# Deferring the input's 1/rms, squaring token rows on ScalarE, and leaving all weight remainders of the first two stages to VectorE

## The chip, the cores and the metric

One Trainium2 chip, 8 cores. Each core computes 128 of the 1024 output frames from its own copy of everything that it needs; the cores exchange nothing. The metric is the device time in microseconds (us) of the slowest core.

## The reference

Two layers run over 16 learned meta tokens and 1024 frames of width 1024 (depth 2, batch 1):

```
h = h + even_layer(h)    # RMSNorm; [q|k|v|g_sb|u|g_ssm] = x @ w_in;
                         # stick-breaking attention over all earlier tokens (8 heads of 64),
                         # S5 scan of u (32 groups of 16 channels, 64 complex states each),
                         # gates silu(g), gelu, a GLU; one output projection
h = h + odd_layer(h)     # RMSNorm; [q|k|v|gate]; sliding-window attention with sinks; silu gate; projection
rmsnorm(x, g) = x * rsqrt(mean(x*x) + 1e-6) * g
```

Everything is float32. Since rmsnorm multiplies a token by one number r, `(x * r * g) @ w` equals `((x * g) @ w) * r`: the factor can be applied to the products. q and k are normalised per head again after that.

## The kernel before

Matrices are kept with features on the 128 partitions and tokens in the free dimension: 1024 features are 8 blocks, and a core sees 1056 token columns (`LT`), cut into 3 chunks of 352 (`CHUNK`). A float32 product is made of three products of rounded parts: `x = x_hi + x_lo`, `w = w_hi + w_lo`, and hi·hi, hi·lo, lo·hi are summed. So each 128-column tile of a weight matrix (512 KB) goes through a pipeline: SyncE's queue (SP) sends it to one of two staging buffers (`send_tiles`, L195), ScalarE rounds it (`round_tile`, L209), an engine subtracts (`rest_tile`, L216) to get the rest, and TensorE makes 24 matmuls for a 128 x 352 result (`tile_product`, L230). A staging buffer is free for the next tile when the rest is made; a hi/lo slot (three) when its last product is made.

TensorE writes the results into 8 PSUM banks in a fixed order (`order`), used round robin: product n may start when result n-8 was taken out. Each engine runs its list in program order.

The stages matter here, each its own block with all engines meeting at the end:

- `input_stage`: x arrives in six pieces of 176 tokens; ScalarE squares, VectorE adds two halves, TensorE sums over features by a matrix of ones (L592), ScalarE takes the root, VectorE makes the reciprocal (L673) and scales x by gain and 1/rms (L676), ScalarE rounds, GpSimd (POOL) makes the rest x_lo (L449). Then come 12 products for u, 8 for the two gates gs and gb, the transposes w1 (L582), the S5 products v (L620) and z (L632). VectorE alone makes the powers of the S5 transition (a chain of small operations), then `ba` in eight complex products of 256 columns; GpSimd makes `ca` likewise, and half of the tiles' rests. u goes through DRAM to be reordered (`move_u`, 16 DMAs on SP's queue).
- `key_stage`: S5's scan runs on VectorE (a tree over chunks, then 32 short scans) and ends in `vc_done`. TensorE makes the values (`v`, 18 products) and 16 units of keys and queries: product `mm`, then ScalarE squares the result and rounds the squares, GpSimd makes the rest of the squares (L855), TensorE sums each head by `ms` (L908, L909), ScalarE takes the root (L955), VectorE the reciprocal (L1060) and scales (L1062). The keys lie where the scan's states lay, so no key can be stored before `vc_done` (ScalarE, L944). The stage ends with four S5 output products `y` (L889, L892). GpSimd makes the rests of its tiles.
- `attention_stage` and `odd_stage` follow and aren't changed.

Of the kernel before, what the change touches and what calls it, by code (L numbers as in the profile page):

```python
# [21 lines left out]
ALU = mybir.AluOpType  # L22
# [213 lines left out]
def kernel_program(nc, a):  # L236
    ctx = ExitStack()
    with ctx:
# [14 lines left out]
        m.headmean, m.means = always.take("headmean", P, F32R), always.take("means", P)  # L253
# [20 lines left out]
        on_dve = ("u0", "u1", "u2", "gs2", "gs3", "gb0", "gb1", "gb2", "v0")  # L274
        m.lo_by = ["dve" if n in on_dve else "pool" for n in TILES[:NT0]]
# [22 lines left out]
        m.xhi, m.xlo = (xs.take(x, KD * LT, F32R).rearrange("p (k n) -> p k n", k=KD) for x in ("x_hi", "x_lo"))  # L298
        s5_views(m)
# [30 lines left out]
def input_stage(nc, m, a, area):  # L330
# [5 lines left out]
    xr = [place[:, KD * PIECE * i:KD * PIECE * (i + 1)].rearrange("p (k n) -> p k n", k=KD)  # L336
          for place in (m.xring, m.vk1) for i in range(NPIECE // 2)]

    caf = m.ca.rearrange("p r g k c -> p (r g k c)")
    sq = [caf[:, KD * PIECE * i:KD * PIECE * (i + 1)].rearrange("p (k n) -> p k n", k=KD) for i in range(2)]  # L340
    rs = [caf[:, 2 * KD * PIECE + PIECE * i:2 * KD * PIECE + PIECE * (i + 1)] for i in range(2)]

    mixf, vcf, uqf, qf = (m.mix.rearrange("p k n -> p (k n)"), m.vc0,
                          m.uq.rearrange("p g c -> p (g c)"), m.qT.rearrange("p k n -> p (k n)"))
    GG = G2 * GC
    t4 = [mixf[:, GG * i:GG * (i + 1)] for i in range(3)] + [qf[:, 2 * GG:3 * GG]]
    pt = [vcf[:, GG * i:GG * (i + 1)] for i in range(3)] + [uqf[:, 0:GG]]
# [4 lines left out]
    small = [m.vk0[:, G * NCH + G2 * i:G * NCH + G2 * (i + 1)] for i in range(13)]  # L352
    dt, zr, zi, er, ei, s1, s2, s3, s4, s5, s8, aneg, _ = small
# [19 lines left out]
    order = [("ms", i) for i in range(4)] + [("u", 0, 0), ("ms", 4), ("u", 1, 0), ("ms", 5), ("u", 2, 0)]  # L373
    order += [("u", t, c) for c in range(1, NCHUNK) for t in range(NU)] + [("u", NU, c) for c in range(NCHUNK)]
    order += [("gs", 0), ("gs", 1)] + [("w1", i) for i in range(8)] + [("gs", 2), ("gs", 3), ("gb", 0)]
    order += [("v", g) for g in range(G2)] + [("gb", 1), ("gb", 2)] + [("z", i) for i in range(4)] + [("gb", 3)]
    for key in order:
        plan.add(key, "roots" if key[0] == "ms" else "act")
# [7 lines left out]
    pool_tiles = [i for i in range(last_tile + 1) if m.lo_by[i] == "pool"]  # L386
    u_parts, z_parts, bb_kept = m.sem("u_parts"), m.sem("z_parts"), m.sem("bb_kept")

    with nc.Block() as block:
        @block.sync  # L390
        def _(sp):
# [4 lines left out]

            piece(0)
            send_tiles(m, sp, 1)
            piece(1)
            piece(2)  # L400
            send_tiles(m, sp, 2)
            piece(3)
            piece(4)
            piece(5)
            send_tiles(m, sp, 3)
# [4 lines left out]
            def move_u(t0, t1):  # L410

                for t in range(t0, t1):
                    sp.wait_ge(u_saved[t], 16)
                for j in range(TC):
                    sp.dma_start(m.uj[GC * j:GC * j + GC, 8 * t0:8 * t1, :],
                                 u_dram[t0:t1].rearrange("t (g c) j s -> j c (t g) s", c=GC)[j]).then_inc(u_moved, 16)

            send_tiles(m, sp, 8)
            move_u(0, NU)
            send_tiles(m, sp, 9)  # L420
            sp.wait_ge(b_used, 1)
            sp.wait_ge(c_copied, 2)
            move_u(NU, 4)
# [4 lines left out]
        def _(pool):  # L428
# [18 lines left out]
            for i in range(NPIECE):  # L447
                pool.wait_ge(x_hi_done, i + 1)
                pool.tensor_tensor(m.xlo[:, :, PIECE * i:PIECE * (i + 1)], xr[i],  # L449
                                   m.xhi[:, :, PIECE * i:PIECE * (i + 1)].bitcast(F32), ALU.subtract).then_inc(x_lo_done, 1)  # L450
            early = 3
            for i in pool_tiles[:early]:
                rest_tile(m, pool, i)

            c = Chain(pool, pool_steps)
            pool.wait_ge(power_ready, 1)
            pool.wait_ge(c_copied, 2)
            cr, ci = m.ca[:, 0, :, 0], m.ca[:, 1, :, 0]
# [1649 lines left out]
```

## Time and profile before

| | |
|---|---|
| time, median of 3 runs | 496.02 us (494.96 to 496.18) |
| the profiled execution | 494.66 us |
| its span, slowest core (3) | 492.9 us (cores: 486.4 to 492.9) |
| busy: PE, DVE, ACT, POOL | 397.2, 364.9, 212.5, 127.6 us |
| input stage, key stage | 0 to 158.84, 158.84 to 299.0 us |
| mean granted TensorE clock, core 3 | 0.917 |

PE is TensorE, PEld its weight loads, DVE VectorE, ACT ScalarE, POOL GpSimd, SPq and ACTq the queues that issue DMAs. L216 is line 216 of the kernel before. "Idle before" is the time that an engine waited just before the instructions of a group, with what ended the wait.

### The profile page before, as it was taken

How to read it: one execution, taken by the hardware profiler on the slowest of the kernel's cores; microseconds unless marked ns; L12 is line 12 of the kernel's file. 1: busy time of each engine (PE TensorE's matmuls, PEld its weight loads, DVE VectorE, ACT ScalarE, POOL GpSimd, SP SyncE). 2: the span in 40 equal slices, each digit the busy share in tenths (PEclk: the TensorE clock that was granted, in tenths of full speed). 3: DMA queues.
4: the chain of work that ended last, by engine and by line, in shares of the span. 5: the costliest groups of instructions: out<-in, count | busy, mean ns of one | idle time of the engine just before them, and what ended most of it. 6: DMA issues, size and time to landing. Idle time of an engine off the chain costs nothing. (4 is left out here: it accounts for less than half of the span.)

```text
span 492.9 us, 7774 instructions; the slowest of 8 cores (486.4 to 492.9 us)
## 1 busy us (share of the span) xinstructions
PE 397.2 (81%) x3033; PEld 360.4 (73%) x3033; DVE 364.9 (74%) x720; ACT 212.5 (43%) x384; POOL 127.6 (26%) x116
## 2 busy tenths in 40 slices
PE   1579999102999999839999996999997778879767
PEld 1469999102998999839999954666687768878557
DVE  2899999999412999958266753599954798988791
ACT  4652343100656022042473432577743446656830
POOL 1243546995042103102583201021200121000000
PEclk9999999755899999959999998699997998989979
DMA  7910049700632522001130004010003846573021
GB/s 210 315 69 18 1 169 159 110 0 5 179 118 52 85 91 85 1 1 44 49 123 1 1 0 172 0 44 2 1 1 116 298 130 235 188 238 106 2 85 44
DMA packets 19236, 43.73 MB, mean 89 GB/s; under 512 B 5360, under 2 KB 9968, under 8 KB 19056
## 3 DMA queue, kind: packets, MB, share of 16 engines
q1 hardware_dynamic: 18624, 41.08, 28.4%
q10 hardware_dynamic: 576, 2.16, 1.4%
q8 instruction: 24, 0.39, 0.3%
q14 instruction: 12, 0.10, 0.1%
HBM read 39.37 MB, written 2.69 MB: 85 GB/s over the span
## 5 line engine op out<-in xcount | busy, mean ns | idle before, releaser
L230 PE MATMUL wide<-x_hi,w_hi_a 128*128 128x352 f32 (+1 forms) x224 | 70.4, 314 | 1.6 <-POOL x_lo L449 1.6
L216 POOL TENSOR_TENSOR w_lo_a<-w_raw_a,w_hi_a 128x1024 fp32r<-128x1024 f32 x18 | 43.5, 2420 | 103.2 <-ACT w_hi_a L209 103.0
L230 PE MATMUL wide<-x_lo,w_hi_a 128*128 128x352 f32 (+1 forms) x224 | 69.8, 311 | 0.0
L230 PE MATMUL wide<-x_hi,w_lo_a 128*128 128x352 f32 (+1 forms) x224 | 69.7, 311 | 0.0
L1060 DVE RECIPROCAL root<-root 128x352 f32<-128x352 f32 (+1 forms) x16 | 34.0, 2126 | 29.7 <-ACT root L955 29.5
L230 PEld LDWEIGHTS wide<-x_hi,w_hi_a 128*128 128x128 f32 x224 | 43.3, 193 | 2.3 <-issue 2.2
L230 PEld LDWEIGHTS wide<-x_lo,w_hi_a 128*128 128x128 f32 x224 | 43.4, 194 | 0.0
L230 PEld LDWEIGHTS wide<-x_hi,w_lo_a 128*128 128x128 f32 x224 | 43.4, 194 | 0.0
L209 ACT ACTIVATE w_hi_a<-w_raw_a 128x1024 fp32r<-128x1024 f32 x32 | 33.5, 1052 | 8.7 <-DMA w_raw_a<-w_even 7.1
L875 PE MATMUL wide<-w_hi_a,x_hi 128*128 128x256 f32 (+1 forms) x96 | 28.1, 293 | 9.8 <-ACT k_or_s L944 9.0
L582 PE MATMUL wide<-ident,k_or_s 128*128 128x128 f32 x24 | 4.7, 374 | 32.8 <-DVEq L739 32.8
L216 DVE TENSOR_TENSOR w_lo_a<-w_raw_a,w_hi_a 128x1024 fp32r<-128x1024 f32 x14 | 17.4, 1250 | 17.5 <-ACT w_hi_a L209 17.3
L1153 PE MATMUL wide<-k_or_s,q_diagonal 128*128 128x512 f32 (+2 forms) x48 | 25.7, 664 | 3.4 <-DVE q_diagonal L1337 3.4
L582 PEld LDWEIGHTS wide<-ident,k_or_s 128*128 128x128 f32 x24 | 4.3, 203 | 33.0 <-DVEq L739 33.0
L855 POOL TENSOR_TENSOR squares_lo<-squares,squares_hi 128x352 fp32r<-128x352 f32 (+1 forms) x16 | 14.1, 884 | 54.1 <-ACT squares_hi L941 50.4
L875 PE MATMUL wide<-w_lo_a,x_hi 128*128 128x256 f32 (+1 forms) x96 | 27.9, 291 | 0.0
L875 PE MATMUL wide<-w_hi_a,x_lo 128*128 128x256 f32 (+1 forms) x96 | 27.7, 288 | 0.0
L592 PE MATMUL wide<-ca,ones 128*128 128x176 f32 x40 | 12.2, 478 | 18.5 <-DVE ca L641 18.5
L1346 DVE TENSOR_TENSOR_SCAN stick<-stick,zero 128x896 f32<-128x896 f32 (+2 forms) x12 | 25.7, 2143 | 0.8 <-ACT stick L1269 0.8
L875 PEld LDWEIGHTS wide<-w_hi_a,x_hi 128*128 128x128 f32 (+1 forms) x96 | 18.4, 191 | 10.3 <-ACT k_or_s L944 9.3
L592 PEld LDWEIGHTS wide<-ca,ones 128*128 128x128 f32 x40 | 10.3, 302 | 19.8 <-issue 10.5
L216 DVE TENSOR_TENSOR w_lo_b<-w_raw_b,w_hi_b 128x1024 fp32r<-128x1024 f32 x16 | 20.3, 1297 | 5.9 <-ACT w_hi_b L209 5.9
(366 smaller groups left out, 1210.7 us busy)
## 6 DMA issues: line engine op xcount, KB each, us to landing
w_raw_a<-w_even SPq DMA_DIRECT2D x24, 512.0 KB, 4.2
w_raw_b<-w_odd SPq DMA_DIRECT2D x12, 512.0 KB, 5.1
w_raw_a<-w_odd SPq DMA_DIRECT2D x6, 512.0 KB, 4.3
w_raw_b<-wo_odd SPq DMA_DIRECT2D x5, 512.0 KB, 4.1
x_ring<-x_cols SPq DMA_DIRECT2D x3, 704.0 KB, 10.4
k_or_s<-x_cols SPq DMA_DIRECT2D x3, 704.0 KB, 14.2
w_raw_a<-wo_even SPq DMA_DIRECT2D x4, 512.0 KB, 7.4
w_raw_b<-wo_even SPq DMA_DIRECT2D x4, 512.0 KB, 10.3
```

The costliest lines, as they stand in the source:

```text
L209: act.activation(m.split[m.split_of[i]][0], m.stage[m.stage_of[i]], ACT.Copy).then_inc(m.w_hi, 1)
L216: eng.tensor_tensor(lo, m.stage[m.stage_of[i]], hi.bitcast(F32), ALU.subtract).then_inc(lo_done(m, i)[0], 1)
L230: ins = nc.tensor.matmul(out, w[:, k], x[:, k, cols], start=(k == 0 and n == 0), stop=(k == KD - 1 and n == 2))
L582: last = nc.tensor.transpose(dst, src, m.ident)
L592: last = nc.tensor.matmul(ring.bank(n)[:, 0:PIECE], m.ones, sq[key[1] % 2][:, k], start=(k == 0), stop=(k == KD // 2 - 1))
L855: pool.tensor_tensor(squares_lo[:, 0:w], squares[u % 2][:, 0:w], squares_hi[u % 2][:, 0:w].bitcast(F32), ALU.subtract).then_inc(sq_split, 1)
L875: last = nc.tensor.matmul(out, x[:, k, cols], w[:, 0:2, k, :], start=(k == 0 and j == 0), stop=(k == KD - 1 and j == 2))
L1060: dve.reciprocal(r, r).then_inc(inverted, 1)
L1153: nc.tensor.matmul(z[:, c], qd[:, i, :], m.kT[:, i // 3, c], start=True, stop=True, skip_group_check=True)
L1346: return dve.tensor_tensor_scan(back, back, zero.broadcast_to((P, n)), first, ALU.mult, ALU.add)
```

## The change

In the input stage x is no longer scaled by 1/rms. ScalarE makes `x_hi` from x times the gain, VectorE makes `x_lo` in one operation from x, gain and `x_hi` (six halves of chunks). The token rows are loaded a second time with tokens on partitions (`x_rows`, nine DMAs of up to 512 KB); ScalarE squares each with a running sum (`rrow`), takes roots three at a time, VectorE inverts and writes them on diagonals, TensorE's ones matrix spreads them over partitions (`ms`, three small matmuls each), and ScalarE keeps the factors in `rinv`. The factor is applied where results leave PSUM, by VectorE (`keep_u`, `scale_gate`, and `keep` for keys and queries) or by ScalarE's scale (values). VectorE makes all rests of the 24 weight tiles of these two stages, and both S5 tensors `ba` and `ca`, in blocks of up to four powers (`turn_inputs`, `turn_outputs`). GpSimd keeps its masks, two memsets, the rests of the squares, and now issues the 16 DMAs of `move_u`. In the key stage the root overwrites the squares, so a unit's squares may be written only when the unit two before is finished.

```diff
-        on_dve = ("u0", "u1", "u2", "gs2", "gs3", "gb0", "gb1", "gb2", "v0")
-        m.lo_by = ["dve" if n in on_dve else "pool" for n in TILES[:NT0]]
+        m.lo_by = ["dve"] * NT0
...
+    order = [("u", 0, 0), ("u", 1, 0), ("u", 0, 1), ("u", 1, 1), ("u", 2, 0), ("ms", 0), ("u", 2, 1), ("u", 0, 2), ("u", 1, 2),
+             ("ms", 1), ("u", 2, 2), ("u", 3, 0), ("ms", 2), ("u", 3, 1), ("u", 3, 2)]
+    order += [("gs", i) for i in range(4)] + [("gb", i) for i in range(4)] + [("w1", i) for i in range(8)]
+    order += [("v", g) for g in range(G2)] + [("z", i) for i in range(4)]
...
+            move_u(0, NU)
+            pool.wait_ge(b_used, 1)
             pool.wait_ge(c_copied, 2)
+            move_u(NU, 4)
...
+            def take_roots(j):
+                v = m.rrow[:, 3 * j:3 * j + 3]
+                act.wait_ge(row_squared, 3 * j + 3)
...
+            def x_low(i):
+                c, h = divmod(i, 2)
+                dve.wait_ge(x_hi_done, i + 1)
+                for k in range(KH):
+                    kk, cols = KH * h + k, slice(CHUNK * c, CHUNK * (c + 1))
+                    ins = dve.scalar_tensor_tensor(m.xlo[:, kk, cols], xr[i][:, k], m.p["ev"][:, kk:kk + 1],
+                                                   m.xhi[:, kk, cols].bitcast(F32), ALU.mult, ALU.subtract)
...
+            gates = [("gs", i) for i in range(4)] + [("gb", i) for i in range(4)]
+            for i, key in enumerate(gates):
+                rest = TILE["gs0"] + 3 + i
+                scale_gate(key)
+                if rest <= TILE["v1"]:
+                    rest_tile(m, dve, rest)
...
+                if i < 3:
+                    turn_outputs(1 + 3 * i, min(3, TC - 3 * i))
...
-    root = [area.take(f"root{i}", CHUNK) for i in range(2)]
+    root = squares
...
                     if u >= 2:
-                        ring.wait_filled(act, index["ms", u - 2])
-                    ring.wait_filled(act, n)
...
+                        act.wait_ge(finished, u - 1)
+                    ring.wait_emptied(act, n)
+                    act.activation(squares[u % 2][:, 0:w], dst, ACT.Square).then_inc(squared, 1)
...
-            for u in range(len(units)):
+            def keep(u):
+                dst, cols, gain = place(u)
+                n = index["mm", u]
+                ring.wait_filled(dve, n)
+                tt(dst, ring.bank(n)[:, 0:cols.stop - cols.start], m.rinv[:, cols], ALU.mult).then_inc(ring.emptied["dve"], 1)
...
+            for u in range(first):
+                keep(u)
+            for u in range(first):
+                finish(u)
+            rests(first - 1)
+            keep(first)
+            rests(first)
+            for u in range(first + 1, len(units)):
+                keep(u)
+                rests(u)
+                finish(u - 1)
+            finish(len(units) - 1)
```

`rests(u)` makes the rests of the tiles that ScalarE rounds after unit u: k1 after unit 2, q0 and q1 after 3, q2 after 5, q3, k2 and k3 after 6, 7 and 8. In the scan k0's rest stands after the tree's first level, v2's and v3's after its last. `finish(u)` is the reciprocal and the scaling of unit u, as before. Units 0 to 5 and 10 to 15 are keys (352 columns), 6 to 9 queries (208).

## Rows read from the trace of the kernel before

**Rows 1.** Windows: from:to, length, busy us (instructions) of PE, PEld, DVE, ACT, POOL; clock, DMA share, GB/s.

```profile
120.53:158.84 38.31, 37.45 (x368) 36.45 (x368) 11.67 (x15) 21.97 (x45) 8.23 (x4) 0.93 0.38 111
158.84:208.00 49.16, 48.96 (x386) 48.56 (x386) 46.42 (x129) 8.33 (x16) 9.85 (x6) 1.00 0.30 68
208.00:217.00 9.00, 0.01 (x1) 0.02 (x1) 8.32 (x46) 0.53 (x2) 0.00 (x0) 0.67 0.00 1
217.00:222.00 5.00, 5.00 (x25) 5.00 (x26) 0.08 (x1) 4.83 (x12) 0.94 (x1) 0.57 0.00 0
222.00:299.00 77.00, 76.25 (x567) 69.07 (x565) 44.68 (x32) 32.18 (x68) 28.83 (x21) 1.00 0.11 35
```

**Rows 2.** Timeline: start us, length us, instruction, count, idle before and its releaser.

```profile
7.98 1.38 ACT L486 ACTIVATE ca<-x_ring 128x1408 f32<-128x1408 f32 x1 [3.69 <-DMA x_ring<-x_cols]
...
30.86 0.63 PE L230 MATMUL wide<-x_hi,w_hi_a 128*128 128x352 f32 x1 [1.56 <-POOL x_lo L449]
...
120.53 1.97 PE L582 MATMUL wide<-ident,k_or_s 128*128 128x128 f32 x8 [32.82 <-DVEq L739]
...
216.99 0.58 PE L875 MATMUL wide<-w_hi_a,x_hi 128*128 128x256 f32 x1 [9.00 <-ACT k_or_s L944]
```

**Rows 3.** Timeline of DVE: two steps of the power chain.

```profile
60.31 0.72 DVE L641 TENSOR_TENSOR v_or_u<-v_or_u 128x16 f32<-128x16 f32 x6
...
61.35 0.73 DVE L641 TENSOR_TENSOR v_or_u<-v_or_u 128x16 f32<-128x16 f32 x6
```

**Rows 4.** Timeline of DVE: one 256-column product beside POOL's work, one after it.

```profile
115.59 0.83 DVE L641 TENSOR_TENSOR qT<-a_powers,k_or_s 128x256 f32<-128x256 f32 x1
...
119.20 0.42 DVE L641 TENSOR_TENSOR qT<-a_powers,k_or_s 128x256 f32<-128x256 f32 x1
```

**Rows 5.** Groups by form, DVE: busy us, mean ns, then idle before.

```profile
L1060 DVE RECIPROCAL root<-root 128x352 f32<-128x352 f32 x12 | 28.2, 2352 | 26.6 <-ACT root L955 26.4
L216 DVE TENSOR_TENSOR w_lo_a<-w_raw_a,w_hi_a 128x1024 fp32r<-128x1024 f32 x14 | 17.4, 1250 | 17.5 <-ACT w_hi_a L209 17.3
L1060 DVE RECIPROCAL root<-root 128x208 f32<-128x208 f32 x4 | 5.8, 1451 | 3.1 <-ACT root L955 3.1
L963 DVE TENSOR_TENSOR s_rows<-k_or_s,a_powers 128x848 f32<-128x848 f32 x4 | 4.0, 1039 | 0.1
```

**Rows 6.** The instructions of line 1062: ns min/median/max, first and last start.

```profile
L1062 DVE SCALAR_TENSOR_TENSOR k_or_s<-k_or_s,params_sb,root x12: 584/585/1865, 224.3 to 290.9; 128x352 f32<-128x352 f32 x12
```

**Rows 7.** Groups by form, POOL, and ACT from 200 to 290 us.

```profile
L216 POOL TENSOR_TENSOR w_lo_a<-w_raw_a,w_hi_a 128x1024 fp32r<-128x1024 f32 x18 | 43.5, 2420 | 103.2 <-ACT w_hi_a L209 103.0
L855 POOL TENSOR_TENSOR squares_lo<-squares,squares_hi 128x352 fp32r<-128x352 f32 x12 | 11.3, 944 | 54.1 <-ACT squares_hi L941 50.4 <-PE wide L909 3.7
...
L209 ACT ACTIVATE w_hi_a<-w_raw_a 128x1024 fp32r<-128x1024 f32 x7 | 7.3, 1051 | 1.7 <-DMA w_raw_a<-w_even 1.7
L955 ACT ACTIVATE root<-wide,eps 128x352 f32<-128x352 f32 x10 | 5.5, 554 | 3.3 <-PE wide L909 2.7 <-DVE k_or_s L1062 0.6
L941 ACT ACTIVATE squares_hi<-squares 128x352 fp32r<-128x352 f32 x11 | 5.5, 498 | 0.3
```

**Rows 8.** DMA issues: count, KB each, median us to landing.

```profile
w_raw_a<-w_even SPq DMA_DIRECT2D x24, 512.0 KB, 4.2
```

**Rows 9.** Windows, columns as in rows 1: transposes, v, z, and a later stretch with gaps.

```profile
121.60:127.50 5.90, 5.90 (x38) 5.90 (x37) 1.32 (x2) 4.56 (x9) 0.00 (x0) 0.65 0.79 160
134.70:142.70 8.00, 7.79 (x130) 7.35 (x129) 1.45 (x2) 5.63 (x17) 2.37 (x1) 1.00 0.48 164
148.10:155.40 7.30, 7.30 (x67) 7.07 (x66) 0.02 (x1) 4.85 (x9) 2.34 (x1) 1.00 0.22 74
...
460.00:470.00 10.00, 6.80 (x37) 4.00 (x35) 7.63 (x16) 8.42 (x19) 0.00 (x0) 1.00 0.00 0
```

**Rows 10.** Line 908 from 265 to 284 us, as rows 6; and the next stage's first DVE row.

```profile
L908 PE MATMUL wide<-squares_hi,headmean x4: 319/324/326, 266.5 to 283.1; 128*128 128x352 f32 x4
...
299.10 0.06 DVE L1324 MEMSET zero<- 128x1 f32 x1 [7.66 <-PEq L833]
```

More of the change, by code:

```diff
@@ L408, in _ @@
             sp.dma_start(dcol[0:GC], a["d_cols"]).then_inc(d_loaded, 16)
[L410 to L423, printed above, removed]
+            for t in range(3, NBLK):
+                row(t)
             send_tiles(m, sp, last_tile + 2)
@@ new lines, in _ @@
+            x_high(3)
+            round_tile(m, act, 2)
+            for t in range(3):
+                square_row(t)
+            take_roots(0)
+            x_high(4)
+            x_high(5)
+            keep_factor(0)
+            square_row(3)
+            square_row(4)
+            round_tile(m, act, TILE["u3"])
+            square_row(5)
+            take_roots(1)
+            round_tile(m, act, TILE["gs0"])
+            keep_factor(1)
+            for t in range(6, NBLK):
+                square_row(t)
@@ L588, in _ @@
                 if key[0] == "ms":
-                    pe.wait_ge(summed, key[1] + 1)
                     ring.wait_free(pe, n)
-                    for k in range(KD // 2):
-                        last = nc.tensor.matmul(ring.bank(n)[:, 0:PIECE], m.ones, sq[key[1] % 2][:, k], start=(k == 0),
-                                                stop=(k == KD // 2 - 1))
+                    for t in range(3 * key[1], 3 * key[1] + 3):
+                        pe.wait_ge(laid, t + 1)
+                        w, o = block_rows(t), P * (t % 3)
+                        last = nc.tensor.matmul(ring.bank(n)[:, o:o + w], m.ones[0:w], diagonal[t % 3][0:w, 0:w], start=True,
+                                                stop=True, skip_group_check=True)
                     last.then_inc(ring.filled, 1)
@@ new lines, in double @@
+            def double(times, cur, nxt):
+                for _ in range(times):
+                    dve.scalar_tensor_tensor(step_a, bc(cur[:, 0], 1, 2), 2.0, cur, ALU.add, ALU.mult)
+                    dve.scalar_tensor_tensor(step_b[:, 0], cur[:, 1], -1.0, cur[:, 1], ALU.mult, ALU.mult)
+                    c.link(tt(step_b[:, 1], cur[:, 0], cur[:, 1], ALU.mult))
+                    c.link(tt(nxt, step_a, step_b, ALU.add))
+                    cur, nxt = nxt, cur
+                return cur, nxt
@@ new lines, in turn_inputs, with turn_outputs @@
+            def turn_inputs(lo, n):
+                pr, pi = (pw[:, TC - lo - n:TC - lo, r][:, ::-1] for r in range(2))
+                turn(m.ba, lo, n, pr, pi, bb, t_in, (ALU.subtract, ALU.add))
+            def turn_outputs(lo, n):
+                pr, pi = (pw[:, lo:lo + n, r] for r in range(2))
+                turn(m.ca, lo, n, pr, pi, [m.ca[:, r, :, 0] for r in range(2)], t_out, (ALU.add, ALU.subtract))
+            keep_u(0, 2)
+            keep_u(1, 2)
+            keep_u(2, 2)
+            rest_tile(m, dve, TILE["gs1"])
@@ L802, in key_stage @@
     for key in order:
[L803 removed]
+        plan.add(key, {"y": "gelu", "mm": "dve"}.get(key[0], "act"))
     ring = m.ring(m.banks, plan)
@@ L918, in _ @@
             act.wait_ge(m.w3_moved, 16 * TC)
-            for key in order:
+            late = ("mm", first - 1)
+            for key in [k for o in order if o != late for k in ((late, o) if o == ("ms", 1) else (o,))]:
                 n = index[key]
```

368 lines of the change are left out of this document (190 added, 178 removed).

## The prediction

> **What bounds the kernel now.** I read the windows by stage first, then the timeline for who releases whom at their ends, then the groups by form for durations. The attention and odd stages (299.0 us on) are unchanged, so everything is decided in two stretches: the input stage, 0 to 158.84, and the key stage, 158.84 to 299.0 (140.2 us) [rows 1, 10].
>
> In the input stage TensorE has three parts. It waits until 30.86 us for the first rest of x, released by POOL; it then works without a gap on u and two gates; it then stands 32.82 us until VectorE has `ba` [rows 2]. From 120.53 to the end TensorE is busy 37.45 of 38.31 us with the transposes, six gates, v and z [rows 1]. So x's scaling and rounding, and then VectorE's S5 powers, set the end. VectorE's part is slow where POOL works too: the same 256-column product took 0.83 us beside it and 0.42 us after [rows 4].
>
> In the key stage TensorE is busy 48.96 of 49.16 us, then stands 9.00 us until ScalarE may store the first key, which waited for VectorE's scan (46.42 us busy in 49.16), then is busy 76.25 of 77 [rows 1, 2]. There the sums of squares follow each other at (283.1 - 266.5)/4 = 4.15 us per unit of keys; those four steps are TensorE's own pace, 24 matmuls and a sum [rows 10]. That pace is what the change must not spoil.
>
> **Input stage, part by part.** The start: the first piece of x lands at 7.98 us [rows 2]. Then ScalarE rounds half a chunk (four operations, some 1.5 us), VectorE has its early power chain (a step of eight small operations lasts 61.35 - 60.31 = 1.04 us [rows 3]; the new form has three to five per step, I take 0.55, so some 6.5 us from 3.1, done at 9.6), then four `x_low` operations of 352 columns at 0.50 (0.585 each alone [rows 6], less overlap) and u0's rest, 1.25 [rows 5]. First product at 12.9 instead of 30.86. It does not shorten the stage by 18 us by itself, since VectorE now has a long queue; I add that up in its order.
>
> u's first eight products and `ms` 0: 7 us at the low clock (0.20 us per matmul of 256 columns at a clock of 0.57 [rows 1], so 0.28 at 352, 24 times), then 3.87 each (4.15 less the two small matmuls of a sum), so u0 is finished with slot 0 at 43.5. Only then may ScalarE round u3 (1.05 [rows 7]); VectorE makes its rest (45.8), the second set of factors (47), the last small S5 terms (49.2), gs0's rest (50.4) and the first `keep_u` that frees a bank (50.9). TensorE, out of banks from 47.7, makes two products, 58.7; ScalarE keeps the third factors at 59.6. Then VectorE: three `keep_u` of chunk 2 at 0.8 and gs1's rest, 63.2; `turn_inputs` of four powers, six operations of 1024 columns at 1.15 (1.25 alone [rows 5]), 6.9, to 70.1; two `keep_u`, 1.0; three powers, six of 768 columns at 0.88 (0.98 to 1.04 for 848 [rows 5]), 5.3, to 76.4; `keep_u` 0.8, 77.2. ScalarE, in order behind this, sends u and rounds gs2, and its rest ends at 80.0. The eight gates: 8 x 0.37 to scale, 7 rests x 1.23 = 8.6, `turn_outputs` 5.3 + 5.3 + 3.7 = 14.3. With only two staging buffers each tile needs rest, DMA 4.2 [rows 8], rounding 1.05, rest; while v0 and v1 are fetched that round trip shows, some 4 us. Sum 3.0 + 8.6 + 14.3 + 4 = 29.9, to 109.9.
>
> The transposes are done but ScalarE copies them only after the last gate: 5.0 (4.56 busy in the window of before), to 114.9. v takes 8.0, z 7.3 [rows 9], the diagonal and the meeting 3.5 as before; v starts after a pause of TensorE, for which I add 1.3 (half speed was seen after the pauses: clock 0.57 behind the 9 us one [rows 1]). End at 135.0, against 158.84: **23.8 us gained**. Bounds: if x's part and the round trips hide, 30; if VectorE's operations with strided or broadcast operands go like those beside POOL (0.83 instead of 0.42) in `turn` alone, 26.5 us of them double and the gain is gone: 2.7 lost. I take the value near the undisturbed row, since POOL computes nothing then.
>
> The 16 DMAs of `move_u` go to POOL's queue. Nothing of before shows the cost there. They start near 65.5, and v needs them at 114.9, 49 us later: below 3 us each they cost nothing, at 4 they cost 15 us. I take nothing.
>
> **Key stage, part by part.** POOL's rests go: k0's, v2's and v3's (2.42 each [rows 7]) held up VectorE's scan for up to their sum, 7.3 us; I take 6.5, between none and that near the upper end, as each began while the scan ran. VectorE makes them itself, 3 x 1.23. The scan's end comes 6.5 - 3.7 = 2.8 us earlier, at 54.8 of the stage instead of 57.6. v's order puts two more products ahead of the stall, so TensorE stands 2 to 3 us, not 9. But then: VectorE makes the reciprocals of units 0 to 2 (each root waits for the one before, as squares and roots share buffers) ahead of k1's rest, which before was POOL's. `keep` 0.5, root, 2.35 + 0.585 three times with two passes through ScalarE: k1's rest ends 17.7 after `vc_done`, and TensorE stands 4.4 us. The product of unit 3 ends 21.7 after `vc_done`, just as before (21.4).
>
> From there the pace is a loop through two engines: `keep`(u) 0.52, square 0.46, rounding 0.50 less 0.1 overlap, root of u-1 0.554 [rows 7], reciprocal 2.352, scaling 0.585 [rows 5, 6], then `keep`(u+1), with 0.03 to 0.04 per hand-over: 5.05 us per key unit, where TensorE needs 4.15. For queries 0.37 + 0.34 + 0.28 + 0.43 + 1.451 + 0.43 and hand-overs, 3.4. Where a tile is rounded and its rest made in between, 1.05 + 1.23 less the root beside it, about 1.9 more. In order, from `keep`(3): 4.9 (two rests), 5.05, 6.8, 6.4, 5.3, 5.3, 3.4, 3.8, then 5.05 each. `keep`(13) ends 21.7 + 41.0 + 10.1 + 0.5 = 73.3 after `vc_done`; then comes its sum (2.1 later: 0.97 of ScalarE, 0.944 of POOL), mm15 3.9, the wait for the sum of 14, y0 3.65, the sum of 15 and three y, 10.95, in all 23.4. Stage: 54.8 + 73.3 + 23.4 = 151.5, against 140.2: **11.3 us lost**. VectorE's own end is 17.6 after `keep`(13) and hides. Bounds: 3 gained, if something cuts the loop below 4.15 and only the scan counts; 18 lost, if the hand-overs and rests fall less well.
>
> **Sum.** 494.66 - 23.8 + 11.3 = 482.2 for the profiled execution; it stands 1.36 below the median, so 483.5.
>
> Two rules of the Trainium skill bear on this and change no term. The page "SBUF — State Buffer", section "SBUF: two separate sides", says that DMAs issued from GpSimd need descriptors written by it, and starve while VectorE holds the shared ports in certain modes. By this rule `move_u` would be the limit. The page "TensorE: Matmul & The Clock Gate", section "HAM oscillation — how this bites in real kernels", says that waits between bursts of matmuls can bring each burst back to the low clock. By this rule the key units would run at half speed.
>
> **Rivals.**
>
> (a) The loop does not set the pace of the key units. For it: VectorE was busy little over half of the late stage (44.68 of 77 [rows 1]). Against: the operations are serial, not only many. Stage -2.8: 494.66 - 23.8 - 2.8 + 1.36 = 469.4.
>
> (b) The input stage gains less, through the two-buffer round trips, stops of ScalarE's in-order queue, or strided writes in `keep_u`. For it: VectorE's queue is long and each wait adds. Price 8, two round trips (4.2 each) more that show: 491.5.
>
> (c) `move_u` from POOL's queue is late: at 4 us each the last lands 13 us after v could start; 496.5. Against: 49 us of room. The first page's rule is this case.
>
> (d) The other side: the one-unit pauses of the new loop (0.9 us, or 2 to 3 around rests) let TensorE's clock fall to 1.2 GHz for the key units. The 24 matmuls then take 7.0 instead of 3.87, a unit 7.7 instead of 5.05; nine units, +24: 507. It turns the sum where a unit lasts 5.05 + 12.5/9 = 6.4. For it: the low clock after the 9 us pause. Against: in 460 to 470 us TensorE is busy 6.80 of 10 and the clock stays 1.00 [rows 9]. The second page's rule is this case; the row of 460 to 470 speaks against it here.
>
> **How the numbers follow.** Forecast as summed 0.60, own range 476 to 490; (a) 0.10; (b) 0.15; (c) 0.08; (d) 0.07. Below 473 is half of (a) and below 494 all of (b): range 472 to 494. Faster by over 0.3% (below 494.5; less than that is no change that can be told): the forecast, (a), (b) less 0.03, a quarter of (c), 0.84. Same 0.06. Slower: (d) and what (c) has beyond it, 0.10.
>
> **What would show it.** First TensorE product near 13 us, input stage ends near 135, DVE 256-column-sized work at half its former time. In the key stage a wait of TensorE for k1's rest of about 4 us; late reciprocals 5.05 us apart, not 4.15, with TensorE waiting for POOL's `squares_lo`; the stage near 151 us. It is wrong if the stages' lengths miss by more than 6 us each, if v waits for `move_u`, or if matmuls of 352 columns show 0.29 us steps in the late key stage.

## The result and the profile after

The changed kernel takes 492.44 us (median of 16 runs) against 496.02 (16 runs): ratio 0.9924, 95% interval 0.9903 to 0.9944. The forecast was 483.5. So the kernel got faster by 3.6 us where 12.5 were foretold. In some executions one die runs at a lower clock; the times, ratios and stage lengths measured below leave those runs and cores out, and e5 to e8 have no ratio, because only one run of the kernel before beside them was free of it.

The profiled execution took 492.13 us. From its page, the busy time of each engine:

```profile
PE 401.8 (82%) x3003; PEld 363.5 (74%) x3003; DVE 346.3 (71%) x707; ACT 209.8 (43%) x378; POOL 46.3 (9%) x63
```

VectorE has 18.6 us less and GpSimd 81.3 us less than before, and TensorE's wait for `ba`, 32.82 us [rows 2], is gone. The timeline shows what came in its place. Columns as in [rows 2], all engines of core 3, in order of time:

```profile
13.94 0.63 PE L230 MATMUL wide<-x_hi,w_hi_a 128*128 128x352 f32 x1 [13.94 <-DVE w_lo_a L216]
...
52.01 0.63 PE L230 MATMUL wide<-x_hi,w_hi_a 128*128 128x352 f32 x1 [3.11 <-DVE w_lo_a L216]
...
52.38 0.79 DVE L638 TENSOR_TENSOR uT<-wide,inverse_root 128x352 f32<-128x352 f32 x1
...
62.54 0.76 DVE L638 TENSOR_TENSOR s_rows<-bank,inverse_root 128x320 f32<-128x320 f32 x1 [5.93 <-ACT inverse_root L498]
...
82.80 1.23 DVE L216 TENSOR_TENSOR w_lo_a<-w_raw_a,w_hi_a 128x1024 fp32r<-128x1024 f32 x1 [1.55 <-ACT w_hi_a L209]
...
84.08 0.54 PE L230 MATMUL wide<-x_hi,w_hi_a 128*128 128x208 f32 x1 [8.72 <-DVE w_lo_a L216]
...
92.34 1.06 ACT L209 ACTIVATE w_hi_a<-w_raw_a 128x1024 fp32r<-128x1024 f32 x1 [6.94 <-DMA w_raw_a<-w_even]
...
93.43 1.23 DVE L216 TENSOR_TENSOR w_lo_a<-w_raw_a,w_hi_a 128x1024 fp32r<-128x1024 f32 x1 [2.25 <-ACT w_hi_a L209]
...
111.26 1.06 ACT L209 ACTIVATE w_hi_a<-w_raw_a 128x1024 fp32r<-128x1024 f32 x1 [3.75 <-DMA w_raw_a<-w_even]
112.35 1.22 DVE L216 TENSOR_TENSOR w_lo_a<-w_raw_a,w_hi_a 128x1024 fp32r<-128x1024 f32 x1 [3.77 <-ACT w_hi_a L209]
...
120.91 0.94 PE L617 MATMUL bank<-v_or_u,x_ring 128*64 128x132 f32 x6 [3.64 <-ACT x_ring L551]
...
196.23 0.39 PE L946 MATMUL wide<-w_hi_a,x_hi 128*128 128x256 f32 x1 [0.85 <-DVE k_or_s L1029]
...
213.33 0.66 PE L230 MATMUL wide<-x_hi,w_hi_a 128*128 128x352 f32 x1 [4.06 <-DVE w_lo_a L216]
...
219.96 0.53 DVE L1029 TENSOR_TENSOR k_or_s<-wide,inverse_root 128x352 f32<-128x352 f32 x1 [6.68 <-PE wide L230]
...
238.51 0.36 PE L979 MATMUL wide<-squares_hi,headmean 128*128 128x208 f32 x1 [2.69 <-POOL squares_lo L929]
...
283.16 0.43 PE L979 MATMUL wide<-squares_hi,headmean 128*128 128x352 f32 x1 [0.76 <-POOL squares_lo L929]
...
295.08 0.06 DVE L1419 MEMSET zero<- 128x1 f32 x1 [6.64 <-PEq L910]
```

Read the waits in brackets from the top. Until 84 us TensorE waits for rests of VectorE. From 84 to 116 ScalarE and, behind it, VectorE wait for weight tiles from DRAM. In the key stage the 9.00 us wait of before [rows 2] has shrunk to 0.85, but 17 us later there is one of 4.06 for k1's rest, and after it one in nearly every unit, for the rest of the squares. The longest of these, 2.69 us, ends at 238.51.

Windows of the same kernel (columns as in [rows 1]): three of the input stage, the product v, the stretch behind the 4.06 us wait, one just behind the 2.69 us wait, and late key units.

```profile
72.00:78.00 6.00, 3.36 (x31) 3.18 (x29) 5.97 (x8) 0.00 (x0) 4.84 (x8) 1.00 0.76 103
78.00:84.00 6.00, 0.00 (x0) 0.00 (x0) 4.17 (x8) 2.27 (x3) 0.00 (x0) 0.57 1.06 111
84.00:92.00 8.00, 7.92 (x48) 7.82 (x48) 7.12 (x10) 1.40 (x2) 0.41 (x1) 0.68 1.00 215
...
121.00:131.20 10.20, 10.20 (x131) 10.20 (x132) 0.00 (x0) 5.87 (x16) 0.00 (x0) 0.72 0.01 2
213.30:218.00 4.70, 4.67 (x16) 4.67 (x17) 0.00 (x0) 0.00 (x0) 0.00 (x0) 0.50 0.32 112
...
239.50:242.50 3.00, 3.00 (x16) 3.00 (x16) 2.96 (x3) 0.00 (x0) 0.00 (x0) 0.50 0.49 173
...
258.00:283.00 25.00, 23.01 (x148) 20.24 (x146) 16.23 (x16) 7.77 (x17) 5.51 (x6) 1.00 0.01 1
```

In the second and third the DMA share (last but one) is full while only 111 and 215 GB/s move. In the fifth and the sixth the granted clock is 0.50, 1.2 GHz. Then the DMA issues from 72 to 97 us, and the reciprocals of the late units:

```profile
v_or_u<-u_reorder POOLq DMA_DIRECT2D x8, 198.0 KB, 8.9
w_raw_a<-w_even SPq DMA_DIRECT2D x3, 512.0 KB, 8.2
u_reorder<-s_rows ACTq DMA_DIRECT2D x1, 528.0 KB, 9.7
v_or_u<-u_reorder POOLq DMA_DIRECT2D x8, 66.0 KB, 3.0
```

```profile
L1137 DVE RECIPROCAL squares<-squares x5: 2352/2353/2354, 262.6 to 282.6; 128x352 f32<-128x352 f32 x5
```

A tile took 8.2 us, not 4.2 [rows 8]. The reciprocals follow each other at (282.6 - 262.6)/4 = 5.00 us, where the units of before came at 4.15 [rows 10].

Stage by stage on the slowest core: input 158.84 to 141.07 (17.8 gained), key 140.2 to 154.0 (13.8 lost), what follows 193.8 to 195.3 (1.5 lost). Median over the eight cores: input 157.6 to 139.4, key 140.3 to 154.0, rest 191.7 to 194.2. Below, "input" and "key" are such medians.

### The profile page after: what moved, and what is told of

It reads as the page before. It is cut to its first block and busy times, and to the rows that moved or that the text cites. A ratio compares the mean times of both kernels' runs of the same rounds, so it can differ in the third digit from the quotient of the medians.

```text
span 490.4 us, 7628 instructions; the slowest of 8 cores (483.3 to 490.4 us)
## 1 busy us (share of the span) xinstructions
PE 401.8 (82%) x3003; PEld 363.5 (74%) x3003; DVE 346.3 (71%) x707; ACT 209.8 (43%) x378; POOL 46.3 (9%) x63
## 3 DMA queue, kind: packets, MB, share of 16 engines
HBM read 43.69 MB, written 2.69 MB: 95 GB/s over the span
## 5 line engine op out<-in xcount | busy, mean ns | idle before, releaser
L230 PE MATMUL wide<-x_hi,w_hi_a 128*128 128x352 f32 (+1 forms) x224 | 75.5, 337 | 35.2 <-DVE w_lo_a L216 35.2
L230 PEld LDWEIGHTS wide<-x_hi,w_hi_a 128*128 128x128 f32 x224 | 47.8, 213 | 36.4 <-DVE w_lo_a L216 22.4
L230 PE MATMUL wide<-x_lo,w_hi_a 128*128 128x352 f32 (+1 forms) x224 | 74.4, 332 | 0.0
L216 DVE TENSOR_TENSOR w_lo_a<-w_raw_a,w_hi_a 128x1024 fp32r<-128x1024 f32 x29 | 35.7, 1236 | 24.1 <-ACT w_hi_a L209 23.9
L1137 DVE RECIPROCAL squares<-squares 128x352 f32<-128x352 f32 (+1 forms) x16 | 34.0, 2126 | 18.6 <-ACT squares L1021 18.6
L1010 ACT ACTIVATE squares<-k_or_s 128x352 f32<-128x352 f32 x12 | 6.0, 497 | 60.3 <-DVE k_or_s L1029 59.6
L929 POOL TENSOR_TENSOR squares_lo<-squares,squares_hi 128x352 fp32r<-128x352 f32 (+1 forms) x16 | 13.8, 862 | 93.2 <-ACT squares_hi L1012 91.6
L1660 PE MATMUL wide<-w_hi_b,split_x 128*128 128x256 f32 (+1 forms) x80 | 16.7, 303 | 4.8 <-DVE w_lo_b L216 4.8
L946 PEld LDWEIGHTS wide<-w_hi_a,x_lo 128*128 128x128 f32 (+1 forms) x104 | 20.3, 195 | 0.0
L946 PEld LDWEIGHTS wide<-w_lo_a,x_hi 128*128 128x128 f32 (+1 forms) x104 | 20.2, 194 | 0.0
L230 PE MATMUL bank<-x_hi,w_hi_a 128*128 128x352 f32 (+1 forms) x64 | 19.5, 305 | 0.0
```

Of the source, the lines that this page charges most:

```text
L216: eng.tensor_tensor(lo, m.stage[m.stage_of[i]], hi.bitcast(F32), ALU.subtract).then_inc(lo_done(m, i)[0], 1)
L230: ins = nc.tensor.matmul(out, w[:, k], x[:, k, cols], start=(k == 0 and n == 0), stop=(k == KD - 1 and n == 2))
L929: pool.tensor_tensor(squares_lo[:, 0:w], squares[u % 2][:, 0:w], squares_hi[u % 2][:, 0:w].bitcast(F32), ALU.subtract).then_inc(sq_split, 1)
L946: last = nc.tensor.matmul(out, x[:, k, cols], w[:, 0:2, k, :], start=(k == 0 and j == 0), stop=(k == KD - 1 and j == 2))
L1010: act.activation(squares[u % 2][:, 0:w], dst, ACT.Square).then_inc(squared, 1)
L1137: dve.reciprocal(r, r).then_inc(inverted, 1)
```

## Experiments on the key stage

All start from the changed kernel unless they say otherwise.

**e1: the key stage's rests back on GpSimd.**

```diff
-m.lo_by = ["dve"] * NT0
+m.lo_by = ["dve" if i <= TILE["v1"] else "pool" for i in range(NT0)]
```

with `rest_tile` at the places where GpSimd had it before.

> The changed kernel, with the rests of the key stage's nine tiles (k0, v2, v3, k1, q0 to q3, k2, k3) made by GpSimd again, as before the change. Theory (the key stage is paced by a serial loop of VectorE and ScalarE, and the rests stand in it): TensorE's wait for k1's rest (4.06 us) and the low clock behind it (2.5 us) go, and the four rests between units 5 and 8 leave the loop (about 1.8 each), while the scan is held up again by some 3 us; the late key units still follow each other at 5.0 us. Key stage from 154.0 to about 143, time about 482. Rival (GpSimd's reads slow VectorE's work throughout, so that VectorE making the rests is a gain): the key stage does not get shorter than 152, time 491 or more.

Measured: key 148.1 to 149.0 on the eight cores instead of 154.0, 490.5 us, ratio 0.9869 (0.980 to 0.9937). That lies between the theory's 143 and the rival's 152: the rests do stand in the loop, but the theory promised twice the gain. The scan is held up again: TensorE's wait there is back at 4.53 us instead of 0.85, and it brings a half clock behind it (0.50 from 196 to 200 us) that the theory did not count. The waits for the rest of the squares fell only from 11.2 to 6.7 us on core 3.

```profile
195.96 0.58 PE L950 MATMUL wide<-w_hi_a,x_hi 128*128 128x256 f32 x1 [4.53 <-DVE k_or_s L1033]
```

So moving the rests to VectorE cost this key stage 5.5 us, although it made the scan's end 2.7 us earlier (54.5 instead of 57.2 into the stage).

**e2: a third buffer for squares and roots, and the finishing step two units behind.**

```diff
+    squares.insert(1, m.rows[:, 0:CHUNK])
...
-                finish(u - 1)
+                if u - 2 >= first:
+                    finish(u - 2)
```

> The changed kernel, with three buffers for squares and roots instead of two, and VectorE finishing unit u-2 instead of u-1 after keeping unit u. Theory (loop keep, square, rounding, root, reciprocal, scaling is serial and sets the pace): the root is ready when VectorE comes to it, so that VectorE needs 3.5 us per key unit plus rests; TensorE sets the pace again at 4.15 us for key units, and the waits of TensorE for the rests of squares go. Key stage from 154.0 to 142 to 145, time about 481 to 484. Rival (VectorE or ScalarE is simply full, or the memory traffic slows them): the pace stays at 5.0 us and the time within 2 us of 492.4.

Measured: key 149.5 to 150.1, 491.6 us, ratio 0.9887 (0.9836 to 0.9939). The sums of squares now start at TensorE's pace. Line 980 of this kernel, columns as in [rows 10]; with a fourth one on another bank between them it is (277.7 - 265.3)/3 = 4.13 us a unit:

```profile
L980 PE MATMUL wide<-squares_hi,headmean x3: 325/327/427, 265.3 to 277.7; 128*128 128x352 f32 x3
```

That the two-engine loop sets the pace of the late units is shown. But 150 is above the 142 to 145 expected: the waits around the late rests (2.70, 1.82, 0.48 and 0.91 us) and the one for k1's rest (3.67) stayed. And behind the 2.70 us wait the clock was 0.50 for 9 us, against some 3 us in the changed kernel:

```profile
237.00:246.00 9.00, 7.18 (x34) 6.92 (x34) 7.01 (x7) 2.02 (x4) 0.62 (x1) 0.50 0.17 58
```

No run separates what the waits and what the low clock cost here.

**e5: k1's rest between the first two finishing steps.**

```diff
 for u in range(first):
     finish(u)
-rests(first - 1)
+    if u == 0:
+        rests(first - 1)
```

> One edit in the changed kernel: VectorE makes the rest of k1 between the first two finishing steps of the key units instead of behind the third (ScalarE has k1 rounded at 205.80, VectorE stands idle from 203.79 to 206.28). Theory: TensorE's wait of 4.06 us for that rest at 213.33 and the half clock behind it (10.41 us for two products that take 7.8) both go, the second finishing step moves back by 0.7 us: the key stage takes 149 us instead of 154.0, the time is near 487.5. Rival: the two finishing steps set the pace and the wait only moves; key stage 152.5 or more, time 491 or more.

Measured: key 147.1 to 148.2, 487.9 us. The 4.06 us wait is gone; the product of unit 3 is kept at 210.96, 17.5 us after `vc_done`, where it was 24.3. The place of this one instruction was worth 6 us: 4.1 of wait, the rest the half clock behind it. The loop is as it was: TensorE waits for the rest of the squares in each late unit.

```profile
210.96 0.52 DVE L1029 TENSOR_TENSOR k_or_s<-wide,inverse_root 128x352 f32<-128x352 f32 x1 [0.28 <-PE wide L230]
...
269.17 0.43 PE L979 MATMUL wide<-squares_hi,headmean 128*128 128x352 f32 x1 [0.61 <-POOL squares_lo L929]
```

**e15: e2 and e5 together, all rests on VectorE.**

> Third squares buffer and early k1 together, all rests on VectorE. Theory: the two parts add, 154.0 less 4.0 (e2) less 5.9 (e5): key stage 144, time near 484, and the 4 to 5 us to e6's 139.2 to 140.4 are the late rests, which only GpSimd takes out of the loop. Rival: with the third buffer VectorE has slack enough for the rests once k1 is early, as in the kernel before with rests on VectorE (137.2): 141 or less, time near 480.

Measured: key 142.7 to 144.6, 479.3 us, ratio 0.9672 (0.9623 to 0.9722). The theory's 144 holds and the rival's 141 does not: the two parts add. What is left are three waits around the late rests:

```profile
230.41 0.39 PE L980 MATMUL wide<-squares_hi,headmean 128*128 128x208 f32 x1 [2.70 <-POOL squares_lo L930]
236.68 0.36 PE L980 MATMUL wide<-squares_hi,headmean 128*128 128x208 f32 x1 [1.49 <-POOL squares_lo L930]
242.95 0.36 PE L980 MATMUL wide<-squares_hi,headmean 128*128 128x208 f32 x1 [3.12 <-POOL squares_lo L930]
```

**e6: e15 with the rests behind k1 on GpSimd.**

```diff
-m.lo_by = ["dve"] * NT0
+m.lo_by = ["dve" if i <= TILE["k1"] else "pool" for i in range(NT0)]
```

> Three edits in the key stage of the changed kernel: the third buffer for the squares with the finishing step two units behind, k1's rest early as in the run beside it, and the rests of the tiles behind k1 (q0 to q3, k2, k3) on GpSimd. Theory: the three losses add, so key stage 149.8 (with the third buffer alone) less 5 for k1, less some 4 of the 5.9 us of waits around the late rests: 141 us, near the kernel before; time near 480, ratio 0.970. Rival: a rest on GpSimd takes 2.4 us in which the rest of the squares queues behind it, and TensorE waits for that: key stage 145 or more, time 484 or more.

Measured: key 139.2 to 140.4, 475.5 and 481.7 us. The rival's queue behind a rest exists but is short (waits of 0.70, 1.81 and 1.82 us for the queries' squares); the late rests on VectorE had cost 3 to 4 us (e15 against e6), the low clock behind their waits included.

**e12: the kernel before, with the key stage's rests on VectorE.**

```diff
-m.lo_by = ["dve" if n in on_dve else "pool" for n in TILES[:NT0]]
+m.lo_by = ["dve" if n in on_dve or i > TILE["v1"] else "pool" for i, n in enumerate(TILES[:NT0])]
```

with the rests in VectorE's list behind the scan's first level, behind the tree, and each ahead of the reciprocal of the unit before.

> The kernel before with one part of the change: VectorE instead of GpSimd makes the rests in the key stage (k0 behind the first level of the scan, v2 and v3 behind the tree, the others ahead of the finishing step before). Its input stage is untouched (158.0) and VectorE still has no keeping step in the key units. Theory: the rests cost the changed kernel time only because VectorE also keeps each unit there; here VectorE has 2.93 us of work in a unit of 4.15, so the key stage takes 138 to 141 us (140.3 before) and the time is within 0.5% of the kernel before. Rival: rests on VectorE cost a key stage some 5 us whatever else it does (what e1 gave back): 144 or more, time 500 or more.

Measured: key 136.6 to 138.0, 492.52 us, ratio 0.9937 (0.9915 to 0.9959). Even below what the theory gave. TensorE's wait for the scan is 6.39 instead of 9.00, and no other wait appeared: TensorE is busy 72.82 of 73.20 us to the end of the stage. Timeline and windows:

```profile
213.27 0.58 PE L870 MATMUL wide<-w_hi_a,x_hi 128*128 128x256 f32 x1 [6.39 <-ACT k_or_s L939]
```

```profile
222.00:295.20 73.20, 72.82 (x541) 65.92 (x539) 46.82 (x38) 31.58 (x67) 11.81 (x14) 1.00 0.12 37
```

The same edit, rests to VectorE, is thus worth 3 us in the kernel before and costs 5.5 in the changed one. The difference is the loop of the changed kernel, and two things make it: `keep` on VectorE, and root and squares in the same two buffers. No run takes `keep` off VectorE again. But with a third buffer the late rests still cost 3 to 4 us (e15 against e6), so the buffers alone do not explain it.

## Experiments on the input stage

**e3: the two pauses filled.** 26 small products of constants ahead of v and ahead of unit 3, so that TensorE has no pause before them.

```diff
+for _ in range(26):
+    nc.tensor.matmul(ring.bank(n)[:, 0:P], m.ident, m.ones, start=True, stop=True)
```

> The changed kernel with 26 small matmuls that write nothing that is used, into the bank of the next product, in TensorE's pause before v and in the one before the product of unit 3. Theory (the pauses let the clock fall to 1.2 GHz, which costs some 2 us behind each): products behind both pauses at the higher clock, v in about 8 us instead of 10.3, the product of unit 3 in 3.9 instead of 6.4; time 3 to 5 us less, about 488. Rival (v is bound by ScalarE's copies and the key units by VectorE's loop, so that TensorE's clock there is hidden): time within 1.5 us of 492.4.

Measured: ratio 0.9928 (0.9888 to 0.9968), input 140.7, key 152.9 to 154.1: no gain. Windows around the fillers and what follows:

```profile
124.00:134.00 10.00, 10.00 (x154) 9.88 (x153) 0.00 (x0) 6.28 (x16) 0.69 (x1) 1.00 0.01 3
211.20:217.10 5.90, 5.90 (x55) 5.90 (x54) 4.09 (x4) 0.47 (x1) 0.00 (x0) 1.00 0.13 31
216.90:224.90 8.00, 8.00 (x53) 8.00 (x52) 1.74 (x3) 2.90 (x4) 0.95 (x1) 1.00 0.14 53
```

The clock stayed at 1.00, and the two products behind the pause took 8.0 us instead of 10.4. That is the price of the low clock there, 2.4 us. But the fillers lasted 5.9 us in a wait of 4.06 and gave 1.8 of it back. The test bounds the term; it is no remedy.

**e4: the reordering of u with long runs.** The transfers read u as it lies, so u reaches the state-space part in the wrong order.

```diff
-                                 u_dram[t0:t1].rearrange("t (g c) j s -> j c (t g) s", c=GC)[j]).then_inc(u_moved, 16)
+                                 u_dram[t0:t1].rearrange("t p j s -> (t p j s)").rearrange(
+                                     "(j c g s) -> j c g s", j=TC, c=GC, s=NCH)[j]).then_inc(u_moved, 16)
```

> The changed kernel, with the 16 DMAs of move_u reading u unordered, in runs of 12.7 KB and 4.2 KB instead of 528 bytes; the same bytes, the same issuing queue. u is then in a wrong order. Theory (the small packets crowd the DMA engines while the gates' weight tiles are fetched, gb0's taking 8.3 us instead of 4.2): the tiles gb0 and gb1 land 3 to 4 us earlier and the input stage ends 2 to 4 us earlier, time about 489. Rival (the fetches are slow for another reason, or are hidden): time within 1 us of 492.4.

Measured: input 137.4, 490.7 us, ratio 0.992 (0.9867 to 0.9972). On core 3 ScalarE waited 3.98 us for the tile gb0, not 6.94.

```profile
89.31 1.06 ACT L209 ACTIVATE w_hi_a<-w_raw_a 128x1024 fp32r<-128x1024 f32 x1 [3.98 <-DMA w_raw_a<-w_even]
```

Tiles and reordering may get in each other's way, but the 2 us to the 139.4 of the changed kernel are little more than what two profiles of one kernel differ by (e11): a hint, not a proof.

**e7: the gates one tile ahead.**

```diff
+            rest_tile(m, dve, TILE["gs2"])
             keep_u(3, 0)
...
             keep_u(3, 2)
-            rest_tile(m, dve, TILE["gs2"])
+            rest_tile(m, dve, TILE["gs3"])
...
-                rest = TILE["gs0"] + 3 + i
+                rest = TILE["gs0"] + 4 + i
```

and ScalarE rounds gs2 and gs3 ahead of the store of the last u tile.

> Input stage alone: ScalarE rounds gs2 and gs3 ahead of the store of the last u tile instead of behind it, VectorE makes their rests right behind the first and the second part of the B tables, and all later tiles of the gates move forward by one place. Theory: VectorE's four waits for rounded weights (1.55, 2.25, 3.77 and 1.13 us, 8.7 in all) were what the forecast of the gate loop missed: with a tile in hand they go but for about 2, the input stage ends 6.5 us earlier (near 133 instead of 139.4 as the median of the cores), time near 486. Rival: the tiles come late because the transfers share the DMA engines with the reordering of u; the waits only move to other tiles: input stage 138 or later, time 491 or more.

Measured: input 138.2, 492.6 us. The rival holds. gs2 and gs3 came early, and the next tile, sent at 75.34, took 10.6 us:

```profile
85.98 1.06 ACT L209 ACTIVATE w_hi_a<-w_raw_a 128x1024 fp32r<-128x1024 f32 x1 [11.52 <-DMA w_raw_a<-w_even]
```

**e9: e7, and the first eight reordering transfers held back until gb1 is rounded.**

```diff
+            pool.wait_ge(m.w_hi, TILE["gb1"] + 1)
             move_u(0, NU)
```

> The gates one tile ahead, as in e7, and the first eight transfers of the reordering of u held back until ScalarE has rounded gb1. Theory: in e7 the tile gb0 took 10.7 us to come (sent behind gs2's rest at 75.30, there at 85.98) while the reordering kept the DMA engines full at 100 to 170 GB/s; with nothing beside it the tile comes in some 4 us as in the kernel before, VectorE's waits of 2.58 and 1.49 us go, and so does TensorE's pause at 92.8: input stage 3 to 5 us shorter than in e7 (138.2 as the median of the cores), near 134. Rival: the transfers only crowd the next tiles or the product v, which waits for them: 137.5 or more.

Measured: input 142.7, ratio 1.0017 (0.9989 to 1.0045). Again the rival. Up to 102.8 VectorE has no wait for a tile at all, as the theory said. Then the tiles sent beside the reordering are late:

```profile
113.38 1.06 ACT L209 ACTIVATE w_hi_a<-w_raw_a 128x1024 fp32r<-128x1024 f32 x1 [7.58 <-DMA w_raw_a<-w_even]
...
114.47 1.23 DVE L216 TENSOR_TENSOR w_lo_a<-w_raw_a,w_hi_a 128x1024 fp32r<-128x1024 f32 x1 [7.40 <-ACT w_hi_a L209]
```

The window in which VectorE runs out of them:

```profile
102.00:108.00 6.00, 2.99 (x16) 2.80 (x15) 2.29 (x4) 1.32 (x2) 0.00 (x0) 0.78 1.03 128
```

**e13: e7 with the first eight transfers cut to a 24th.** The rest is set to zero, so the state-space part lacks nearly all of u0 to u2.

```diff
-            move_u(0, NU)
...
+            pool.memset(m.uj[:, 0:8 * NU, :], 0.0).then_inc(consts, 1)
+            pool.wait_ge(consts, 8)
+            for j in range(TC):
+                pool.dma_start(m.uj[GC * j:GC * j + GC, 0:1, :],
...
```

> The gates one tile ahead, as in e7, but of the first eight transfers of the reordering of u only a 24th is moved (one of the 24 groups; the others are set to zero, so the state-space part of the output lacks the tiles u0 to u2). Theory: the DMA engines, kept full by the reordering from 72 to 92, are what the input stage waits for through the weight tiles. Then gb0 comes in 4 to 5 us instead of 10.7, VectorE's waits of 2.58 and 1.49 us go, nothing is pushed behind as in e9, and the input stage ends 4 to 6 us earlier than in e7 (138.2 as the median of the cores): 132 to 134. Rival: VectorE's own work and the two staging buffers set the end: 136.5 or more.

Measured: input 134.3 (133.7 to 135.9), ratio 0.9822 (0.9771 to 0.9872). The theory holds: 3.9 us less than e7. DMA issues from 72 to 92 us and a window of the same stretch:

```profile
w_raw_a<-w_even SPq DMA_DIRECT2D x3, 512.0 KB, 4.4
u_reorder<-s_rows ACTq DMA_DIRECT2D x1, 528.0 KB, 3.8
```

```profile
78.00:84.00 6.00, 0.46 (x5) 0.28 (x3) 5.72 (x9) 0.84 (x1) 1.53 (x4) 0.93 0.12 39
```

The tile takes 4.4 us, and the store of u on another queue 3.8 instead of 9.7. The same window had a DMA share of 1.06 in the changed kernel.

**e8, e14, e10: the combinations.** e8 is e6 and e7 together, e14 the same kernel measured again, e10 has e9's held-back transfers too.

> The edits of the two runs before it together (third squares buffer, early k1, late rests on GpSimd, gates one tile ahead). Theory: they lie in different stages and add: input stage near 133, key stage near 141, time near 474, ratio 0.955. Rival: what the stages behind take grows by as much as they start earlier (tiles of the odd stages not there): time 478 or more with the two stages as short.

> The kernel of e8, measured again: input stage 138.7, key stage 139.2, as there; ratio to the kernel before 0.965 if the input stage is worth what e10 lacks of it (0.9705, with an input stage of 142.1), 0.970 or more if not.

> e8 with the first eight transfers of the reordering held back in the same way. If the theory for e9 holds, the input stage ends near 134 and the time is 3 to 5 us under that of e8; if its rival holds, within 1 us of e8.

Measured: e8 input 138.7, key 139.2, 477.2 us. e14 input 137.7, key 139.2, 476.9 us, ratio 0.9642 (0.9584 to 0.9700). e10 input 142.1, key 139.2, 481.1 us, ratio 0.9705 (0.9675 to 0.9734): the rival. e14 beats both kernels: it is 3.6% below the kernel before and, by the two ratios (0.9642/0.9924), 2.8% below the changed one. In e8 the sums of squares start 4.15 us apart in the late units, (260.9 - 244.3)/4:

```profile
L985 PE MATMUL wide<-squares_hi,headmean x4: 324/326/329, 244.3 to 260.9; 128*128 128x352 f32 x4
```

**e11: the changed kernel again.**

> The changed kernel unchanged, beside the others on the same chip: 492.4 us, ratio 0.992 to the kernel before, with its stages as before (input stage 139.4 as the median of the cores, key stage 154.0). It is the measure for the runs beside it.

Measured: 492.6 us, ratio 0.9941 (0.9908 to 0.9973), input 138.0, key 154.0. So an input median moves by some 1.5 us from one profiled execution to the next, and gains of that size there are not told apart; e13's 3.9 is.

## Why the prediction was wrong in size

The direction, both stages' signs and the two mechanisms of the key stage held. The size did not. Profile against profile the forecast was -12.5 and the result -2.5: 6.0 of the difference lie in the input stage, 2.5 in the key stage, 1.5 behind it. Two terms failed in the main. A tile beside the reordering was priced "DMA 4.2" and took 8.2. And, but for v, the products behind a pause of TensorE were priced at full speed, in both stages: 1.6 us too little behind the pause of 3.11 us in the input stage, 2.6 behind the one of 4.06 in the key stage.

**Input stage: 23.8 foretold, 17.8 measured.** By the milestones of the prediction, core 3:

- First product at 13.94, not 12.9. The `keep_u` that frees a bank began at 51.13 and took 0.77, so the bank was free at 51.9, not 50.9.
- "TensorE, out of banks, makes two products, 58.7": they ended at 61.3. The pause ended at 52.01, and they took 9.28 us, not 7.7, as the clock was 0.84 from 52.0 to 61.3. Third factors 62.5 instead of 59.6. Failed by 2.9.
- `keep_u` at 0.5 was taken from a dense row; writing to a transposed view, neighbours 132 elements apart, it took 0.79. The undisturbed row was the right one to take, as 256-column products took 0.40 to 0.43 us here, like the 0.42 of [rows 4]. With operations of 1024 columns at 1.22, not 1.15, gs2's rest ended at 84.0 instead of 80.0, 1.1 more.
- The gate loop, "some 4 us" of round trips: VectorE waited 2.25, 3.77 and 1.13 us in it, 7.15 in all, and the last gate was ready at 116.5, not 109.9: another 2.6. The step that failed is "DMA 4.2". That was the price of a tile with no reordering beside it [rows 8]. I had looked at the reordering only for when it lands, and found 49 us of room. It landed in time. What it took was the DMA engines, from tiles that had no room. e7 and e9 moved the cost about without getting rid of it, and e13 took the cause away. "Nothing of before shows the cost there" was wrong too. In the kernel before the same eight transfers kept the DMA share over 1 at 115 GB/s. No tile was sent behind them until they had landed, but a store of u was, and its 528 KB took 11.7 us. A window of before, and the one store issued from 80 to 90 us there:

```profile
84.00:90.00 6.00, 3.71 (x34) 3.53 (x32) 5.78 (x9) 3.49 (x5) 5.77 (x8) 1.00 1.21 115
u_reorder<-s_rows ACTq DMA_DIRECT2D x1, 528.0 KB, 11.7
```

- Transposes, v, z and the end: 20.15 + 4.3, foretold 20.1 + 5.0. v's clock was 0.72 and v took 10.2 us instead of 9.3; the rest fell short by as much.

Rival (b) had this, round trips that show; it was priced 491.5 and given 0.15. It named ScalarE's order, strided writes and two-buffer trips, of which the second and third had a part. That its 491.5 lies so near the 492.44 is partly luck: its price was 8 and the input stage lost 6.0; the rest came from the key stage and behind it.

**Key stage: 11.3 lost foretold, 13.8 measured.** The scan's end came 54.5 into the stage, foretold 54.8. The wait for k1's rest was 4.06, foretold 4.4. The late pace 5.00, foretold 5.05. From the product of unit 3 to the end 75.1, foretold 75.0. The one step missed lies between: that product ended 24.3 after `vc_done` instead of 21.7. I charged the wait but ran the products behind it at full speed, though I had the half clock behind the 9 us pause before me [rows 1]; here it was 0.50 behind one of 4.06. e3 prices it at 2.4 us, and e5, taking the wait away, gave back both. Rival (d) was wrong for most of the units it priced: in the late ones, with waits of 0.2 to 0.8 us, the clock was 1.00. It was right around the rests, where it had named waits of 2 to 3 us: behind the 2.69 us wait the clock was 0.50 for some 3 us. The 75 us from unit 3 to the end of the stage were met all the same. That waits between bursts bring a burst back to the low clock (the Trainium skill, "TensorE: Matmul & The Clock Gate", "HAM oscillation — how this bites in real kernels") the traces bear out behind waits of 2.7 to 9 us, and not in the late units.

**Rival (a)** was wrong, the loop does set the pace: e2 makes it 4.13. **Rival (c)** was wrong as priced: the 16 transfers were issued in 9 us and v waited for ScalarE's copies, not for them. Its 13 us do not follow from its own numbers either: 16 transfers at 4 us less 49 us of room are 15. The harm went through the shared DMA engines. That DMAs issued from GpSimd starve while VectorE holds the shared ports (the Trainium skill, "SBUF — State Buffer", "SBUF: two separate sides") no run here shows: in e13 eight small ones from GpSimd landed in 1.9 us (median) while VectorE was busy 5.72 of 6 us, and the eight of 198 KB took 8.9 us from GpSimd's queue where they had taken 11.4 from SyncE's in the kernel before.

**Behind the key stage** the code is unchanged and 1.5 us were lost on the slowest core. The eight cores of any one kernel spread from about 190 to 195 us there, and e12, whose later stages are those of the kernel before, has a median of 194.3 against 191.7. I take it for scatter; it is not settled.

The 3.6 us of the medians are more than the 2.5 of the profiles because the profiled execution of before lay 1.36 under its median and that of after 0.31.

## What to carry to other kernels

- When a step moves onto an engine that is already in a loop with another one, price the loop, not the engine's load: the same rests were a gain where VectorE stood outside it and a loss where it stood in it. Two cheap tests tell: one more buffer, and the place of the first instruction that another engine waits for.
- A transfer with time to spare is not free. Look at the DMA share while it runs and at which small, late-sent transfers fall into that window. Look in the trace of before as well: what runs beside the same transfer there shows the price.
- Price the products behind a pause of TensorE at the clock that the trace shows behind pauses like it, and not the pause alone.

## What the runs showed of the hardware

- Around eight reordering transfers of 198 KB, in runs of 132 floats, the DMA share was 0.76 to 1.06 for 20 us while only 103 to 215 GB/s moved. Beside them a 512 KB tile took 8 to 10.6 us instead of 4.4, and a 528 KB store on another queue 9.7 instead of 3.8 (11.7 in the kernel before).
- A pause of TensorE of 4.06 us was followed by 4.7 us at a granted clock of 0.50, a wait of 2.69 us by 3 us at 0.50 and one of 2.70 us in e2 by 9 us of it. In e8 two waits of 1.8 us, 5 us apart, were followed by 3 us at 0.50 (236 to 239). Waits below 1 us in each 5 us unit left it at 1.00.
- VectorE multiplies 352 columns from PSUM into a dense row in 0.52 us and in 0.79 into a view whose neighbours lie 132 elements apart.
